# Gate and output projections of the last layer as direct fp32 products on two 64-column tiles, with the late rows folded to 128 partitions

**Trace summary.** How to read it: one execution, slowest core, us unless ns; L and a number is a source line. 1 busy time by engine, 2 the same in 40 slices (tenths; PEclk the granted TensorE clock), 3 DMA queues, 4 the chain that set the end, 5 groups by cost and what they waited for, 6 DMA issues and landing times.

```text
span 848.8 us, 8258 instructions; the slowest of 8 cores (827.7 to 848.8 us)
## 1 busy us (share of the span) xinstructions
PE 689.4 (81%) x3056; PEld 434.4 (51%) x3056; DVE 472.0 (56%) x594; ACT 334.4 (39%) x479; POOL 46.4 (5%) x32
## 2 busy tenths in 40 slices
PE   2768587799999888798889998699486867598995
PEld 1625345566667655555556564556254545343452
DVE  1003403443346656564554464844899999971886
ACT  2502202244346555444444364534332322230674
POOL 0001101100000000000000000000212111100002
PEclk9878697799999999889999998899798989899898
DMA  9789999999999999999999999679764655479991
GB/s 280 254 251 325 318 313 334 329 307 341 345 344 309 278 343 345 323 301 336 333 340 298 316 344 343 241 264 337 275 248 165 250 193 199 158 241 332 337 364 53
DMA packets 35403, 246.31 MB, mean 290 GB/s; under 512 B 4058, under 2 KB 5114, under 8 KB 5858
## 3 DMA queue, kind: packets, MB, share of 16 engines
q1 hardware_dynamic: 35172, 245.46, 86.0%
q10 hardware_dynamic: 192, 0.33, 0.1%
HBM read 244.92 MB, written 0.85 MB: 290 GB/s over the span
## 4 chain that ended last, share of the span: by engine, by line
PE 46%; DMA 23%; DVE 16%; DVEq 7%; ACT 4%; ACTq 2%; issue 2%; SPq 0%
DMA w_raw<-in_weights 18%; PE acc L484 10%; PE acc L485 9%; PE acc L486 9%; PE vec_acc L428 6%; DVE w_lo L990 6%; DVE conv_t L1236 5%; DMA w_raw<-in_mods 4%; DVE work L316 3%; DVEq L1237 2%; DVEq L1231 2%; PE acc L472 2%; ACTq L837 2%; ACT w_hi L721 2%; DMA x_seq<-in_x_seq 2%
## 5 line engine op out<-in xcount | busy, mean ns | idle before, releaser
L990 DVE TENSOR_TENSOR w_lo<-w_raw,w_hi 128x1024 fp32r<-128x1024 f32 x225 | 285.4, 1313 | 131.4 <-ACT w_hi L721 126.6
L721 ACT ACTIVATE w_hi<-w_raw 128x1024 fp32r<-128x1024 f32 x225 | 226.8, 1051 | 247.9 <-DMA w_raw<-in_weights 184.4
L484 PE MATMUL acc<-w_hi,h_hi 128*128 128x512 f32 (+1 forms) x306 | 140.9, 460 | 69.4 <-DVE w_lo L990 65.9
L485 PE MATMUL acc<-w_lo,h_hi 128*128 128x512 f32 (+1 forms) x306 | 129.0, 422 | 0.0
L486 PE MATMUL acc<-w_hi,h_lo 128*128 128x512 f32 (+1 forms) x306 | 129.0, 422 | 0.0
L484 PEld LDWEIGHTS acc<-w_hi,h_hi 128*128 128x128 f32 (+1 forms) x306 | 59.1, 193 | 119.6 <-DVE w_lo L990 64.3
L428 PE MATMUL vec_acc<-w_raw,cond_cols 128*32 128x512 f32 x768 | 98.3, 618 | 14.2 <-DMA w_raw<-in_mods 14.2
L484 PE MATMUL acc<-w_hi,seq_hi 128*128 128x512 f32 x160 | 69.0, 431 | 19.8 <-DVE w_lo L990 19.8
L472 PE MATMUL acc<-w_raw,h 128*128 128x512 f32 (+1 forms) x156 | 76.7, 622 | 1.0 <-DMA w_raw<-in_weights 1.0
L486 PEld LDWEIGHTS acc<-w_hi,h_lo 128*128 128x128 f32 (+1 forms) x306 | 59.4, 194 | 18.5 <-issue 1.0
L485 PEld LDWEIGHTS acc<-w_lo,h_hi 128*128 128x128 f32 (+1 forms) x306 | 59.6, 195 | 18.0 <-issue 4.2
(11 more groups left out here) (158 smaller groups left out, 620.2 us busy)
## 6 DMA issues: line engine op xcount, KB each, us to landing
w_raw<-in_weights SPq DMA_DIRECT2D x132, 1024.0 KB, 11.7
w_raw<-in_ada_w SPq DMA_DIRECT2D x64, 1024.0 KB, 10.7
w_raw<-in_mods SPq DMA_DIRECT2D x32, 1024.0 KB, 19.0
x_seq<-in_x_seq SPq DMA_DIRECT2D x2, 1024.0 KB, 11.5
consts<-in_consts SPq DMA_DIRECT2D x1, 896.0 KB, 6.9
cache_k_rows<-in_cache_k SPq DMA_DIRECT2D x1, 640.0 KB, 13.7
v<-in_cache_v SPq DMA_DIRECT2D x1, 640.0 KB, 10.7
final_g<-in_final_g SPq DMA_DIRECT2D x1, 512.0 KB, 21.7
```

The source lines that it names most:

```text
L484: pe.matmul(out, xh, wh, start=(kt == 0), stop=False)
L485: pe.matmul(out, xh, wl, start=False, stop=False)
L721: act.activation(w_hi[:, hi_slot(n)], half_of(raw, i, n), ACT.Copy).then_inc(hi_ready, 1)
L990: dve.tensor_tensor(half_of(w_lo, i, n), half_of(raw, i, n), w_hi[:, hi_slot(n)].bitcast(F32), ALU.subtract).then_inc(lo_ready, 1)
```

**Old kernel.**

| quantity | value |
|---|---|
| time, median of 3 runs | 847.63 us (847.12 to 848.23) |
| the profiled execution's own time | 850.66 us |
| its span, slowest core (core 6) | 848.8 us, mean granted clock 0.904 |
| spans of the 8 cores | 827.7 to 848.8 us |
| TensorE matmul / VectorE / ScalarE / GpSimd busy | 81% / 56% / 39% / 5% |
| moved | 246.31 MB, mean 290 GB/s |

**Reference program.**

```python
# layer 0: attention mixer
y = concat(windowed_gqa(qa, ka, va), neighbourhood(qb, kb, vb)) * silu(z)
x = x + gate0 * (y @ w_out)
# layer 1: convolution mixer
def conv_mixer(h, w_in, dw, dw_b, ln_g, ln_b, w_out):
    a, g, z = jnp.split(h @ w_in, 3, axis=-1)
    u = a * jax.nn.sigmoid(g)
    u = depthwise_conv(u, dw, width=31, centred) + dw_b
    y = jax.nn.silu(layer_norm(u, ln_g, ln_b)) * jax.nn.silu(z)
    return y @ w_out
x = x + gate1 * conv_mixer(h, ...)
# end: rms_norm(x, final_g); keys and values of the context are outputs too
```

**Change tried.** The changed kernel computes the same. Its parts:

- All 32 units of the gate z and of the output projection are direct. Each contraction tile of such a unit is two products of 64 tokens by 256 columns, one on the 64-column tile of output partitions 0 to 63, one on that of 64 to 127. So the 64 rows of 2048 come out folded: rows of 1024 on 128 partitions. The host permutes the weights' columns to match.
- In the GLU every odd half is direct, from its first unit on (before: three of eight halves, from the ninth unit on).
- Layer norm, gate, update and final norm work on 128 partitions x 1024. Their sums over a row are closed by small matmuls with a matrix `fold`, which adds partition p and p + 64. The second half of the residual is moved to partitions 64 to 127 by a DMA.
- The tap products are stored output token by output token, so that the sum reads 31 neighbours. VectorE makes all of them. The convolution's bias comes in as a matmul with a row of ones.
- The order of the loads: seven modulation blocks stand ahead of the first GLU unit, then one behind each third unit, then 37 units alone. The load of `final_g` moves to the turn between the layers.

The diff, cut to its core (unchanged lines are left out):

```diff
-PLAN += "wawaa" * 9 + "waw" + "wwwww" + "aaa" + "ww" + "wa" * 5 + "w" * 33 + "wa" * 8 + "w" * 16
+PLAN += "wawaa" * 9 + "waw" + "wwwww" + "a" * 7 + "wwwa" * 9 + "w" * 37
...
-        SIDE_USES += [("ln_g", 2 * (_k - HEADS)), ("ln_g", 2 * (_k - HEADS) + 1)]
-SIDE_USES += [("shift1", 0)] + [("ln_b", j) for j in range(4)] + [("x1", g) for g in range(4)]
-SIDE_USES += [("u", 0), ("u", 1), ("c", 0), ("u", 2), ("c", 1), ("u", 3), ("c", 2), ("c", 3)]
-SIDE_USES += [("y2", 0), ("y2", 1)] + [("gate1", j) for j in range(4)] + [("y2", 2), ("y2", 3)]
-U_LN = U_CZ + 10
-U_AT, C_AT = (12, 20, 28, 34), (21, 29, 37, 41)
+        SIDE_USES.append(("ln_g", _k - HEADS))
+SIDE_USES += [("shift1", 0)] + [("ln_b", j) for j in range(2)] + [("x1", g) for g in range(4)]
+LATE = [(12, "u", 0), (20, "u", 1), (22, "c", 0), (28, "u", 2), (30, "c", 1), (35, "u", 3), (38, "c", 2), (41, "c", 3)]
+LATE += [(42, "mu", 0), (44, "var", 0), (47, "y2", 0), (50, "gate1", 0), (51, "gate1", 1), (53, "y2", 1)]
+SIDE_USES += [(name, i) for _, name, i in LATE] + [("fin", 0)]
...
-            return U_GLU + 8 <= u < U_LN and n % 8 in (1, 3, 6) or U_LN <= u < U_P or n == 2 * (W_UNITS - 1)
+            return u >= U_CZ or u >= U_GLU and n % 2 == 1
...
-        def products(f):
-            place = fing[:] if f % 2 else work[:]
-            return place[:, 0:TAPS * OUT].rearrange("p (a b) -> p a b", a=TAPS)
-        def tap_products(e, f):
-            window = uT[:, f, TAP0:TAP0 + OUT]
-            moved = bass.AP(window.tensor, window.offset, [window.ap[0], [1, TAPS], [1, OUT]])
-            taps = par[:, PC_TAPS + f * TAPS:PC_TAPS + (f + 1) * TAPS]
-            return e.tensor_tensor(products(f), moved, taps.unsqueeze(2).broadcast_to([P, TAPS, OUT]), ALU.mult)
+        products = work[:, 0:TAPS * OUT].rearrange("p (b a) -> p b a", a=TAPS)
...
-            feed(U_P + 4)
-            sp.wait_ge(conv_done, 4)
-            sp.dma_start(fing[0:OUT], final_g.broadcast_to([OUT, D])).then_inc(fg_in, 16)
+            feed(U_GLU)
+            sp.wait_ge(x_done, 4)
+            for h in range(2):
+                row = (gate, z_gate)[h]
+                sp.dma_start(row[0:1, FOLD:D], dw_b[:, h * FOLD:(h + 1) * FOLD]).then_inc(dwb_in, 16)
+                src = final_g[:, h * FOLD:(h + 1) * FOLD]
+                sp.dma_start(fing[h * OUT:(h + 1) * OUT], src.broadcast_to([OUT, FOLD])).then_inc(fg_in, 16)
+            feed(U_GLU + 5)
+            sp.wait_ge(side_ready, USE["x1", 3] + 1)
+            sp.dma_start(x[OUT:P, 0:FOLD], x[0:OUT, FOLD:D]).then_inc(x_moved, 16)
-                cols = slice(i * D // 2, (i + 1) * D // 2)
-                sp.dma_start(y_out[:, cols], conv[0:OUT, cols]).then_inc(y_sent, 16)
-            sp.wait_ge(y_sent, 16 * 2)
+                for h in range(2):
+                    sp.dma_start(y_out[:, h * FOLD + i * N:h * FOLD + (i + 1) * N],
+                                 conv[h * OUT:(h + 1) * OUT, i * N:(i + 1) * N]).then_inc(y_sent, 16)
+            sp.wait_ge(y_sent, 16 * 4)
...
-                            pe.wait_ge(y2_ready, kt // 4 + 1)
+                            pe.wait_ge(y2_ready, kt // 8 + 1)
+                        if c >= C_CZ:
+                            col = (c - C_CZ) % 2 * N // 2 if c < C_P else 0
+                            for h in range(2):
+                                rows = slice(h * OUT, (h + 1) * OUT)
+                                tokens = y2T[:, kt // 2, kt % 2 * OUT:(kt % 2 + 1) * OUT] if c >= C_P else h1[:, kt, 0:OUT]
+                                piece = slice(i * N + h * N // 2, i * N + (h + 1) * N // 2)
+                                end = pe.matmul(acc_of(c)[0][rows, col:col + N // 2], tokens,
+                                                half_of(raw, W_LOADS[u], n)[:, piece], start=(kt == 0), stop=(kt == KT - 1))
+                            continue
-                            if c >= C_P:
-                                out = out[0:OUT]
-                                full = h1[:, kt, 0:OUT] if c >= C_P else h1[:, kt]
-                                end = pe.matmul(out, full, half_of(raw, W_LOADS[u], n)[:, cols],
+                                end = pe.matmul(out, h1[:, kt], half_of(raw, W_LOADS[u], n)[:, cols],
-                            elif c >= C_P:
-                                xh, xl = h_hi[:, kt, 0:OUT], h_lo[:, kt, 0:OUT]
...
+                if j == 0:
+                    pe.wait_ge(dwb_in, 32)
+                rows = slice(j // 2 * OUT, (j // 2 + 1) * OUT)
+                pe.matmul(bank[rows], ones[0:1, 0:OUT], dwb_row(j), start=True, stop=False)
+                    end = pe.matmul(bank[rows, i * P:(i + 1) * P], convT[:, 4 * j + i], ident, start=False, stop=(i == 3))
+            def fold_sums(name, parts):
+                bank = fill(name, 0)
+                n = parts.shape[1]
+                for i in range(n):
+                    end = pe.matmul(bank[:, 0:1], fold[:], parts[:, i:i + 1], start=(i == 0), stop=(i == n - 1))
+                end.then_inc(side_ready, 1)
...
-                act.activation(conv[0:OUT, j * N:(j + 1) * N], bank[0:OUT], ACT.Copy,
-                               accum_out=small[0:OUT, 16 + j:17 + j]).then_inc(free("c", j), 1)
+                rows = slice(j // 2 * OUT, (j // 2 + 1) * OUT)
+                i = j % 2
+                act.activation(conv[rows, i * N:(i + 1) * N], bank[rows], ACT.Copy,
+                               accum_out=small[rows, 16 + i:17 + i]).then_inc(free("c", j), 1)
...
-                if f % 2 == 0:
-                    dve.drain()
-                    tap_products(dve, f)
-                    dve.drain()
-                else:
-                    dve.wait_ge(prod_ready, f // 2 + 1)
-                dve.tensor_reduce(convT[:, f], products(f).rearrange("p a b -> p b a"), mybir.AxisListType.X, ALU.add)
-                dve.drain().then_inc(conv_sum, 1)
-                dve.tensor_scalar(convT[:, f], convT[:, f], par[:, PC_DWB + f:PC_DWB + f + 1], None, ALU.add)
+                window = uT[:, f, TAP0:TAP0 + OUT]
+                moved = bass.AP(window.tensor, window.offset, [window.ap[0], [1, OUT], [1, TAPS]])
+                taps = par[:, PC_TAPS + f * TAPS:PC_TAPS + (f + 1) * TAPS]
+                dve.drain()
+                dve.tensor_tensor(products, moved, taps.unsqueeze(1).broadcast_to([P, OUT, TAPS]), ALU.mult)
+                dve.drain()
+                dve.tensor_reduce(convT[:, f], products, mybir.AxisListType.X, ALU.add)
...
-                if j:
-                    feed(u0 + 4)
-                    conv_tile(4 * j - 1)
-                for i in range(4 if j == 3 else 3):
-                    feed(u0 + 6 + 2 * i if j < 3 else u0 + (5, 6, 8, 9)[i])
-                    if j == 3 and i == 2:
-                        silu_gate(C_CZ, 8, z_gate[0:OUT, 0:N], OUT)
-            feed(U_LN + 1)
-            silu_gate(C_CZ + 1, 9, z_gate[0:OUT, N:2 * N], OUT)
+                for i in range(4):
+                    feed(u0 + (5, 6, 8, 10)[i])
+            silu_gate(C_CZ + 1, 8, z_gate[:, 0:N])
+            bank = wait_side(dve, "mu", 0)
+            dve.tensor_copy(small[:, 20:21], bank[:, 0:1]).then_inc(free("mu", 0), 1)
+            dve.drain().then_inc(mu_ready, 1)
...
+                ln_scale(j)
+            bank = wait_side(dve, "var", 0)
+            rstd(2, bank[:, 0:1], small[:, 23:24], -1.0)
+            dve.drain().then_inc(free("var", 0), 1)
+            for j in range(2):
+                ln_affine(j)
+            dve.wait_ge(lt_ready, 1)
+            ln_silu(0)
+            silu_gate(C_CZ + 3, 9, z_gate[:, N:FOLD])
+            dve.wait_ge(lt_ready, 2)
+            ln_silu(1)
+            copies_to(VECTORS)
+            for j in range(2):
+                dve.tensor_copy(gate[:, j * N:(j + 1) * N], bank).then_inc(free("gate1", j), 1)
+            dve.drain()
+            dve.wait_ge(x_moved, 16)
+                update(C_P + j, N // 2)
...
-    parts += [units_of(w1[:, 2 * D:]), units_of(conv_w_out[0], True)]
+    halves = np.arange(D).reshape(2, D // N, N // 2).transpose(1, 0, 2).reshape(-1)
+    pairs = np.arange(D).reshape(2, KT // 2, P).transpose(1, 0, 2).reshape(-1)
+    parts += [units_of(w1[:, 2 * D:][:, halves]), units_of(conv_w_out[0][pairs][:, halves], True)]
```

284 lines of the change are left out of this document (123 added, 161 removed).

**After the run.** Change in run time: -7.0%.

The changed kernel took 790.43 us, the median of 4 runs (785.85 to 804.35), against 847.93 us for the kernel before on the same chip. The ratio is 0.930, 95% interval 0.926 to 0.934: faster by 57 us. The forecast was 775 us, its own range 766 to 787 us, and the range for 8 in 10 762 to 800 us. The time lies inside the wide range and above the narrow one, 15 us above the point. In some executions of any of these kernels the cores of one die show a lower granted clock and take some per cent longer; they are in the medians given here but not in the ratios, so a difference between two kernels is read from the ratios.

What follows compares the result with a forecast made beforehand. The weight stream sets the pace, with holes from VectorE and the turn. From 523 us, 80.1 MB at 330 GB/s take 243 us, to 766; with the tail a 776 us span, so 775 us; own range 766 to 787, 8-in-10 762 to 800.

Steps and rivals of the forecast that it cites:

- What bounds the kernel: Late part: the weight stream is otherwise saturated but has two holes; VectorE delays TensorE, which delays the loads.
- the long hole: 604 to 748 us, DMA share 0.55: put down to VectorE, worth 56 us.
- the short one: 541 to 554 us, DMA share 0.33: the turn from attention to convolution layer, worth 8 us.
- Taps: Convolution taps on VectorE: products 2.22 us, contiguous sums 2.3 us, a tile 4.6 us (6.0 at the upper bound).
- TensorE in gate and output units: Direct units as two 64-column tiles that overlap: 1.9 us a unit, 3.4 us without overlap.
- Rivals D and E: Last 32 units: D (0.06), two tiles do not overlap, 800 us; E (0.05), TensorE also stays at 1.2 GHz, 905 us.
- rival C: Last 32 units: TensorE, waiting for loads, runs at 1.2 GHz, 3.6 us a unit; 803 us in all; chance 0.08.
- The loads through the turn: Seven modulation blocks ahead keep slots refilling; GLU starts near 539 us, 4 us later, with nothing of the stream waiting.
- I put the stalls at 4 us a group ... which the ring of seven still takes: GLU groups of 8 units: TensorE 31 us plus 4 us of stalls, 35.5 us against the stream's 33.9.
- Five or six loads behind: End of the GLU units: TensorE finishes near 676 us, weights landed about 660; the ring of seven takes that lag.
- The sum: Whole kernel: last weights land at 766 us, span 776 us; 776 + 1.9 - 3.0 = 775 us.
- Rival B: GLU groups: VectorE stays the pace; the contiguous sum takes 3.6 us, or the split waits are longer; 790 us; chance 0.20.

Runs made afterwards that it cites:

- unpaired: Changed kernel with both 256-column products of the last 32 units on the full array, one after the other, all 128 tokens: 820.60 us, ratio 0.968.
- x1_first: Changed kernel with the last four of seven modulation blocks moved behind the turn's transposes (line 671) on TensorE: 793.57 us, ratio 0.925.
- inter: Changed kernel with one split between product and sum on VectorE, and u stored by ScalarE ahead of two units' copies: 774.94 us, ratio 0.914.
- order_only: Changed kernel with only VectorE's finer order, a split between each product of the taps and its sum; u stored late: 776.84 us, ratio 0.915.
- strided: Changed kernel with tap products stored tap by tap, so sums read with a step of 64 floats: 802.83 us, ratio 0.947.
- after_again: The changed kernel itself, unaltered, run again on the same chip: 790.90 us, ratio 0.928.

**Why the prediction came out as it did.**

*What bounds the kernel.* Right. The stream sets the time, VectorE made the long hole, and the short one was the turn.

*Taps.* Right, and better than forecast: 2.22 us for a sum, where 2.3 was taken, and 2.22 to 2.23 for every product. A split took 1.2 us where 1.15 was put. A tile is 4.6 us (598.60 to 603.12 and a gap).

*TensorE in gate and output units.* Right: 1.95 us a unit, forecast 1.9. Rivals D and E fell. `unpaired` makes D's condition true: 800 forecast, 820.6 measured. The form cost what was said (3.6 us against 3.5), but its 32 units began at 688 us instead of 676.

*The clock in the last units.* Right to give rival C little. From 753 us on TensorE works 1.95 of 2.5 to 3.5 us a unit and waits for each load, and the window is at 0.99:

```profile
725.00:774.00 49.00, 42.21 (x346) 24.64 (x344) 9.00 (x16) 7.89 (x15) 0.46 (x1) 0.99 0.96 328
```

The Trainium skill, page TensorE: Matmul & The Clock Gate, section HAM oscillation — how this bites in real kernels, speaks of matmul steps that are shorter than the wait for the next transfer. Here the step is longer, 1.95 us against waits of 0.5 to 1.6 us, so the rule spoke less for rival C than the prediction has it. Behind waits of 3.0 to 3.8 us in the GLU groups TensorE did fall to 1.2 GHz (products at 0.43 us).

*The loads through the turn.* Right in what mattered: the share is 1.00 and 1.01 from 523 to 554 us. Wrong in a size: the GLU was to start at 539 us and did at 545.1. The blocks landed 3 us later than forecast (533.1 instead of 530), and what follows ran at a granted clock of 0.50, 3.68 + 6.70 = 10.4 us where 8.3 were put. The rows it was put from were not at full clock either, as this window of the kernel before shows:

```profile
529.00:531.00 2.00, 2.00 (x11) 2.00 (x11) 0.34 (x2) 0.25 (x1) 0.00 (x0) 0.50 1.06 360
```

At full clock the two take 1.9 + 3.8 us (`x1_first`). What the late start cost by itself is not settled: `x1_first` took it back without a difference that can be told, and on top of `inter` it was worth some 4 us.

*The step that failed: "I put the stalls at 4 us a group ... which the ring of seven still takes".* The first term was too small. Beside the wait for the split of up to 3.8 us stands the clock that it costs: the unit behind it takes 5.8 us (604.31 to 607.24 + 2.90) instead of 3.1. That makes 6.5 us, where 4 were put. With it a group needs 31 + 6.5 = 37.5 us; measured are 36.6 and 38.2, where 35.5 were forecast (31 + 4 are 35) and the stream needs 33.9. That this wait was what the missing time hung on, `inter` and `order_only` show.

The second term was the cover of the ring. "Five or six loads behind" was taken as harmless. But slots that hold weights not yet used can't be in flight. From 560 to 720 us a load took this long from issue to landing:

```profile
DMA to landing us min/median/max: 4.9/9.6/15.8
```

At 3.18 us a load, 9.6 us is an estimate of three loads in flight; the other four slots wait for TensorE. (From 742 to 770 us, where TensorE keeps up, the median is 17.2 us, over five loads.) A pause of three loads' time therefore empties the queue, and behind the first stall SyncE issued nothing from 600.8 to 610.2 us:

```profile
600.51 0.33 SPq L355 DMA_DIRECT2D w_raw<-in_ada_w  x1
610.16 4.62 SPq L355 DMA_DIRECT2D w_raw<-in_weights  x3
```

The stream has a hole behind each stall, here behind the second:

```profile
648.00:656.00 8.00, 8.00 (x35) 4.69 (x36) 7.83 (x5) 3.88 (x6) 0.00 (x0) 1.00 0.54 175
```

No run changed the number of slots, so how the loss splits between the two terms is not shown. The GLU units end at 693.4 us instead of 676: 6 us are the later start and 11 their own length, 148 instead of 137 us. The last tile ends at 719.8 instead of 702, and the stream at 778 instead of 766. The chain of norm, gate and transposes took 17 us from the last tile (719.8 to 737), forecast 15. It has no hole of its own behind it: from 742.4 us on the chain of waits runs through the loads, and the end took 8.7 us where 8 was put.

*The sum.* Of the 15.4 us, 12.5 are the span: 788.5 instead of 776. The other 3 come from turning a profiled execution into a median: before, it lay 3.0 us above the median, after, 0.2. No step of the argument bears on these 3 us.

*Rival B* named the place rightly (a tile ahead of a split) and its time, 790 us, is the time measured. That it hit the number is luck, as its reason is not what happened: the sums are not 3.6 us, and VectorE is not the pace, being idle a quarter of the time. It was an order in which one split of each group stood behind a whole tile. `strided`, which makes B's first condition true, takes 803. Most of B's weight should have gone to the second half of its own sentence, "or the split waits are longer".

**What to carry to other kernels.**

When two engines are fed in a fixed order, add up the stalls apart from the loads: an engine with a quarter of its time free still stops the stream where one long piece stands ahead of a short one that others wait for. Put the short piece in between; here that alone was worth some 14 us, as much as reading the sums contiguously. Price a stall of TensorE with the slow clock behind it, and do not count a consumer's lag inside a ring as free: at four loads behind, an estimated three of seven slots kept the stream going through the next stall.

**What the runs showed of the hardware that I had not expected.**

A float32 sum over 31 neighbours costs what a product of as many elements costs, 2.22 us against 2.23 for 1984 elements on 128 partitions, and 3.55 us with a step of 64 floats (`strided`).

In some executions the granted clock was neither 1.00 nor 0.5 for stretches in which TensorE never stood still, as in the one profiled of the changed kernel:

```profile
571.00:577.00 6.00, 6.00 (x21) 2.64 (x20) 1.27 (x2) 1.06 (x1) 0.00 (x0) 0.82 0.98 320
```

Single-pass products then start about 0.26 us apart instead of 0.23 (618.21, 618.48, 618.74 us). The profiled execution of `after_again` has no such stretch, and the medians of the two sets of runs are the same (790.43 and 790.90 us). The Trainium skill, page TensorE: Matmul & The Clock Gate, section Seeing it yourself, names a third state of 13/16 of the clock, or 81.2%, set by a limiter of current for a whole die. The row at 0.82 agrees with its size. Its reach does not agree: in `inter` cores 2 and 3 stood at 0.81 from 400 to 440 us, while cores 0 and 1 of the same die were at 1.00 from 416 to 428 us and had 1.00 or 0.5 in every record of that execution. No run here tells what set it.
